# A three-layer network in one kernel: the last two slots of each stage done row tile by row tile, with the first tile's norm between

## The edit

The last two `wide` slots of every stage (`na`, `nb`) are no longer done one after the other. A new `border` does both slots' quarters of row tile 0, then those of row tile 1, with tile 0's norm listed among the latter, and tile 1's sum and square behind. `first_unit` then begins with tile 0 of the next unit, and tile 1's transposes stand between its halves. The feed-forward stages now use `first_unit` for their first unit too, in rows: ScalarE copies both row tiles' sums from the banks (`up_copy`), and TensorE turns them with 8 transposes into banks 4 and 5 (`up_turn`), where the rest of the stage reads them.

```diff
         self.units.append((self.slot, banks, m))
         ns = [self.next_slot(), self.next_slot()]
         self.crossed.add(ns[0])
-        for si, tt in ((0, 0), (1, 0), (0, 1), (1, 1)):
+        self.add("tok", u, 0, 0, 0)
+        self.add("tok", u, 0, 0, 1)
+        self.add("tok", u, 1, 0, 0)
+        self.second_tile(m, 0)
+        self.add("tok", u, 1, 0, 1)
+        self.second_tile(m, 2)
+        for si in range(2):
             for half in range(2):
-                self.add("tok", u, si, tt, half)
-                if tt == 1 and half == 1:
+                self.add("tok", u, si, 1, half)
+                if half == 1:
                     self.split(ns[si] + RING)
-                if tt == 1:
-                    self.pump()
-            if tt == 0:
-                self.second_tile(m, 2 * si)
+                self.pump()
         return u
+
+    def prepare(self):
+        if self.late:
+            self.hurry()
+
+    def border(self, ka, ca, kb, cb, ready=lambda: None):
+
+
+        m = self.norms
+        self.norms += 1
+        more = m < 6
+        na = self.next_slot()
+        self.crossed.add(na)
+        self.ends.append(na)
+
+        def quarter(n, tt, hf):
+            self.add("wide", n, tt, hf, *((ka, self.at[ca]) if n == na else (kb, self.at[cb])), False, n != na, "x")
+        for hf in range(2):
+            quarter(na, 0, hf)
+            self.pump()
+        ready()
+        nb = self.next_slot()
+        for hf in range(2):
+            quarter(nb, 0, hf)
+            self.pump(hf == 0)
+            self.add("residual", m, 0, hf)
+            if more:
+                self.add("square", m, 0, hf)
+        if more:
+            self.add("root", m, 0)
+            self.add("scale", m, 0, 0)
+            self.add("scale", m, 0, 1)
+        quarter(na, 1, 0)
+        quarter(na, 1, 1)
+        self.split(na + RING)
+        self.prepare()
+        quarter(nb, 1, 0)
+        self.add("residual", m, 1, 0)
+        if more:
+            for ci in range(4):
+                self.add("high", m, 0, ci)
+                if ci < 2:
+                    self.add("low", m, 0, ci)
+                if ci == 1:
+                    self.add("square", m, 1, 0)
+        quarter(nb, 1, 1)
+        self.split(nb + RING)
+        self.add("residual", m, 1, 1)
+        if more:
+            self.add("square", m, 1, 1)
+            self.add("low", m, 0, 2)
+            self.add("low", m, 0, 3)
+            self.add("root", m, 1)
+            self.prepare()
+            self.add("scale", m, 1, 0)
+            self.add("scale", m, 1, 1)
+
+    def summed(self, m, q):
+
+        return 4 * self.ends[m - 1] + (3, 4, 7, 8)[q]
...
-        for i in range(4):
+        for i in range(2):
             self.until((a.name, i))
-            self.wide(2 * i, self.at[a.name, i], i == 0, i == 3, "x")
+            self.wide(2 * i, self.at[a.name, i], i == 0, False, "x")
+        self.until((a.name, 2))
+        self.border(4, (a.name, 2), 6, (a.name, 3), lambda: self.until((a.name, 3)))
         self.drain()
...
     def ffn(self, f, m):
-        self.norm()
-
         def rows(i):
             for part in range(5 if f.conv else 4):
                 self.add(("up0", "up1", "up2", "up3", "up4")[part if f.conv or not part else part + 1], f, i)
@@ -485,22 +546,33 @@
                     self.over.add((f.name, i))
                 yield
 
-        for i in range(13):
+        def turned_rows():
+            self.add("up_copy", f, 1)
+            yield
+            self.add("up_turn", f)
+            yield from rows(0)
+
+        f.units[0] = self.first_unit(m, (0, 1))
+        self.add("up_copy", f, 0)
+        f.chunks[0] = self.chunk((f.name, 0))
+        self.hiq.append(turned_rows())
+        for i in range(1, 12):
             if i < 11:
                 f.units[i] = self.unit(m, (4 + 2 * (i % 2), 5 + 2 * (i % 2)), True)
                 f.chunks[i] = self.chunk((f.name, i))
                 g = rows(i)
                 next(g)
                 self.hiq.append(g)
-            if i > 1:
-                d = i - 2
+            d = i - 2
+            if 0 <= d < 9:
                 self.until((f.name, d))
-                self.wide((2 * d) % 8, f.chunks[d], d == 0, d == 10, "x")
+                self.wide((2 * d) % 8, f.chunks[d], d == 0, False, "x")
                 f.freed[d] = self.slot
+        self.until((f.name, 9))
+        self.border(2, (f.name, 9), 4, (f.name, 10), lambda: self.until((f.name, 10)))
...
-        for i in range(4):
-            self.wide(2 * i, ks[i], i == 0, i == 3, "x")
+        for i in range(2):
+            self.wide(2 * i, ks[i], i == 0, False, "x")
             if i == 0:
                 for j in range(2, 4):
                     self.add("m_turn", c, j, self.pt(("m", j)), ks[j])
+        self.border(4, ("merged", 2), 6, ("merged", 3))
...
+def up_sums(K, f, i):
+
+    if i == 0:
+        return K.bank[4:6], (K.S["turned"], f.m // 2 + 1)
+    return [K.bank[b] for b in K.sched.units[f.units[i]][1]], (K.S["slot"], unit_end(K, f.units[i]))
...
+    def up_copy(f, tt):
+        W.wait_ge(S["slot"], 4 * sched.units[f.units[0]][0] + 4 * tt + 4)
+        s.activation(f.rows[:, tt, :], K.bank[tt], ACT.Copy).then_inc(S["rows"], 1)
...
-            W.wait_ge(S["slot"], 4 * sched.ends[m - 1] + 2 * tt + hf + 1)
+            W.wait_ge(S["slot"], sched.summed(m, 2 * tt + hf))
...
+    def up_copy(f, tt):
+        read[tt] = [(S["rows"], 2 * (f.m // 2) + tt + 1)]
+
+    def up_turn(f):
+
+        W.wait_ge(S["rows"], 2 * (f.m // 2) + 2)
+        claim(4, 5)
+        for n in range(4):
+            for tt in range(2):
+                o = (n % 2) * SEQ + tt * P
+                t = pe.transpose(K.bank[4 + n // 2][:, o:o + P], f.rows[:, tt, n * P:n * P + P], K.ident)
+        t.then_inc(S["turned"], 1)
```

More of the change, by code:

```diff
@@ L192, in constants @@
     }
-PREP = 1
 WAITS = ((4, 1), (6, 1))
@@ L368, in wide @@
         n = self.next_slot()
-        if last and emptied == "x":
-            self.ends.append(n)
         for tt in range(2):
@@ L375, in wide @@
                     self.split(n + RING)
-                self.pump(not last or 2 * tt + hf < PREP)
+                self.pump()
     def attention(self, a, hg, ready, values, finish):
@@ L408, in mixer @@
         ng, nT = a.ng, a.nT
-        self.norm(between, True)
+        if m == 0:
+            self.norm(between, True)
         turned, vals, units = [], [0, 0], qk_units(ng)
@@ L494, in ffn @@
                 self.hiq.append(g)
-            if i > 1:
-                d = i - 2
+            d = i - 2
+            if 0 <= d < 9:
                 self.until((f.name, d))
-                self.wide((2 * d) % 8, f.chunks[d], d == 0, d == 10, "x")
+                self.wide((2 * d) % 8, f.chunks[d], d == 0, False, "x")
                 f.freed[d] = self.slot
+        self.until((f.name, 9))
+        self.border(2, (f.name, 9), 4, (f.name, 10), lambda: self.until((f.name, 10)))
     def third(self, c, m):
         a = c.band
-        self.norm(split=True)
         pair, silu, out = [0], [], self.over
@@ L673, in third @@
         self.add("merged", c)
-        ks = [self.chunk(("m", j)) for j in range(4)]
+        ks = [self.chunk(("merged", j)) for j in range(4)]
         for j in range(2):
             self.add("m_turn", c, j, self.pt(("m", j)), ks[j])
-        for i in range(4):
-            self.wide(2 * i, ks[i], i == 0, i == 3, "x")
+        for i in range(2):
+            self.wide(2 * i, ks[i], i == 0, False, "x")
             if i == 0:
@@ L877, in ffn_views @@
     f.name, f.m, f.conv, f.cw = name, m, cw is not None, cw
+    f.rows = by2(K.arena[:, 2048:3072])
     f.Y = [K.arena[:, 1024 * i:1024 * i + 1024].rearrange("p (n t) -> p n t", n=4) for i in range(2)]
@@ L896, in build @@
                                    "hi", "lo", "slot", "pt", "rot", "nt", "xnew", "sqd", "root", "pow", "scaled", "xh", "xl", "hh", "hl",
-                                   "cv", "tapped", "fsilu", "fmul", "v_own")}
+                                   "cv", "tapped", "fsilu", "fmul", "v_own", "rows", "turned")}
         K.x = sb("x", [P, 2, D])
@@ L929, in build @@
         s.ffn(FC, 5)
-        for tt in range(2):
-            for hf in range(2):
-                s.add("residual", 6, tt, hf)
         assert s.slot == len(slots), (s.slot, len(slots))
@@ L1213, in turned_high @@
         s.activation(K.HH[:, base:base + 2, :], K.bank[6 + p % 2].rearrange("p (k t) -> p k t", k=2), ACT.Copy).then_inc(S["hh"], 1)
+    def up_copy(f, tt):
+        W.wait_ge(S["slot"], 4 * sched.units[f.units[0]][0] + 4 * tt + 4)
+        s.activation(f.rows[:, tt, :], K.bank[tt], ACT.Copy).then_inc(S["rows"], 1)
     def up0(f, i):
         y = f.Y[i % 2]
-        W.wait_ge(S["slot"], unit_end(K, f.units[i]))
+        banks, done = up_sums(K, f, i)
+        W.wait_ge(*done)
         if i >= 2:
             W.wait_ge(S["hl"], f.chunks[i - 2] + 1)
```

(19 more changed lines are left out.)

## The program it belongs to

```python
def rmsnorm(x, gain):
    xf = x.astype(jnp.float32)
    y = xf * lax.rsqrt(jnp.mean(xf * xf, axis=-1, keepdims=True) + RMS_EPS)
    return (y * gain.astype(jnp.float32)).astype(x.dtype)

# first_block, DEPTH = 2 layers
        hn = rmsnorm(x, attn_norm[i])
        x = x + mixer(hn, ...)            # dilated attention (3 groups), then causal attention
        hn = rmsnorm(x, ffn_norm[i])
        x = x + conv_ffn(hn, ffn_w_up[i], ffn_conv_w[i], ffn_conv_b[i], ffn_w_down[i])

# second_block, one layer
        h = rms_norm(x, attn_norm[l])
        proj = h @ w_in[l]
        ...
        merged = gates[:, :, 0] * (y_dn @ w_branch_dn[l]) + gates[:, :, 1] * (y_swa @ w_branch_swa[l])
        x = x + merged @ w_out[l]
        h2 = rms_norm(x, ffn_norm[l])
        x = x + (jax.nn.silu(h2 @ w_gate[l]) * (h2 @ w_up[l])) @ w_down[l]
```

## Where the time went without the edit

| what | value |
|---|---|
| time, median of 3 | 1349.09 us |
| profiled execution: time, span | 1350.08 us, 1348.3 us |
| TensorE matmul busy (PE) | 1289.1 us, 96% |
| TensorE weight load busy (PEld) | 1123.2 us, 83% |
| VectorE, ScalarE, GpSimd busy | 836.1, 668.1, 172.3 us |
| PE's share of the chain that ended last | 87% |
| PE waiting for `L1410`, the norm's scaling | 18.2 us in 13 waits, the longest 9.5 us, before the first matmul |
| mean granted clock | 0.982 |

### One profiled run, no edit

The page is one execution under the profiler, slowest core; times in us unless marked ns, Lnnn a source line. Parts: engine busy times, 40 slices in busy tenths (PEclk is TensorE's granted clock), DMA queues, the critical chain, the costliest instruction groups (busy, mean ns, idle before and its releaser), DMA issues.

```text
span 1348.3 us, 19431 instructions
## 1 busy us (share of the span) xinstructions
PE 1289.1 (96%) x7834; PEld 1123.2 (83%) x7834; DVE 836.1 (62%) x1432; ACT 668.1 (50%) x1086; POOL 172.3 (13%) x228
## 2 busy tenths in 40 slices
PE   6999999998899999999989999999988999999998
PEld 5878788787699999877769999977877877899997
DVE  5475646755367666766566666675778456654443
ACT  5444444444255555555555555565863334544442
POOL 0062204521000000032100000011026000000000
PEclk9999999999699999999999999999999999899999
DMA  6642325322035455453224555446232124355551
GB/s 253 218 158 92 126 94 184 121 103 95 31 126 188 184 184 186 174 187 121 99 94 141 207 188 185 171 170 233 95 125 95 63 94 182 133 185 188 188 188 63
DMA packets 27977, 199.20 MB, mean 148 GB/s; under 512 B 3104, under 2 KB 3120, under 8 KB 4592
## 3 DMA queue, kind: packets, MB, share of 16 engines
q1 hardware_dynamic: 26928, 192.98, 39.6%
q0 software_dynamic: 816, 4.68, 0.9%
q10 hardware_dynamic: 144, 0.30, 0.1%
HBM read 195.33 MB, written 2.62 MB: 147 GB/s over the span
## 4 chain that ended last, share of the span: by engine, by line
PE 87%; DVE 6%; ACT 4%; POOL 2%; issue 1%; DMA 0%; POOLq 0%; DVEq 0%; ACTq 0%
PE ps L1881 30%; PE ps L1863 22%; PE ps L1896 18%; PE ps L1928 4%; PE ps L1955 3%; PE ps L2056 2%; PE ps L1941 2%; DVE wl L1390 2%; ACT wh L1143 1%; PE ps L1916 1%; POOL small L1001 1%; PE ps L1843 1%; DVE arena L1648 1%; POOL arena L1027 1%; ACT arena L1151 1%
## 5 line engine op out<-in xcount | busy, mean ns | idle before, releaser
L1143 ACT ACTIVATE wh<-raw 128x1024 fp32r<-128x1024 f32 (+1 forms) x366 | 374.2, 1050 | 308.6 <-PE ps L1881 187.4
L1390 DVE TENSOR_TENSOR wl<-raw,wh 128x1024 fp32r<-128x1024 f32 (+1 forms) x366 | 439.4, 1226 | 95.5 <-ACT wh L1143 95.5
L1001 POOL TENSOR_TENSOR small<-small,keep 128x16 f32<-128x16 f32 (+2 forms) x36 | 72.3, 2010 | 913.1 <-DVE small L1403 533.2
L1881 PE MATMUL ps<-XH,wh 128*128 128x256 f32 x1152 | 188.9, 287 | 0.0
L1881 PE MATMUL ps<-XL,wh 128*128 128x256 f32 x1152 | 186.3, 284 | 0.0
L1881 PE MATMUL ps<-XH,wl 128*128 128x256 f32 x1152 | 185.9, 284 | 0.0
L1881 PEld LDWEIGHTS ps<-XH,wh 128*128 128x128 f32 x1152 | 162.5, 194 | 5.2 <-issue 3.1
L1881 PEld LDWEIGHTS ps<-XL,wh 128*128 128x128 f32 x1152 | 160.3, 194 | 0.0
L1881 PEld LDWEIGHTS ps<-XH,wl 128*128 128x128 f32 x1152 | 159.8, 193 | 0.0
L1863 PE MATMUL ps<-wh,XL 128*128 128x512 f32 (+1 forms) x496 | 148.3, 402 | 0.3 <-DVE XL L1418 0.3
L1863 PE MATMUL ps<-wh,XH 128*128 128x512 f32 (+1 forms) x496 | 141.0, 406 | 3.6 <-ACT wh L1143 3.5
(11 more groups left out here) (202 smaller groups left out, 1343.1 us busy)
## 6 DMA issues: line engine op xcount, KB each, us to landing
raw<-in_w SPq DMA_DIRECT2D x181, 1024.0 KB, 4.9
scr<-arena POOLq DMA_DIRECT2D x1, 1536.0 KB, 8.6
raw<-in_w SPq DMA_DIRECT2D x2, 528.0 KB, 3.6
x<-in_x SPq DMA_DIRECT2D x2, 512.0 KB, 4.9
arena<-scr POOLq DMA_DIRECT2D x1, 1024.0 KB, 6.4
out<-x SPq DMA_DIRECT2D x2, 512.0 KB, 2.6
arena<-in_c POOLq DMA_DIRECT2D x1, 908.0 KB, 5.1
arena<-in_a POOLq DMA_DIRECT2D x1, 800.0 KB, 4.9
```

The source lines that it names most:

```text
L1001: return g.tensor_tensor(v, v, K.kt["mhalf"][:, 0:n], ALU.pow)
L1143: s.activation(K.wh[n % RING][:, o], K.raw[n % RAW][:, o], ACT.Copy).then_inc(S["hi"], 1)
L1390: v.tensor_tensor(K.wl[n % RING][:, o], K.raw[n % RAW][:, o], K.wh[n % RING][:, o].bitcast(F32), ALU.subtract).then_inc(S["lo"], 1)
L1881: e = pe.matmul(o, wt[:, j, cols], xa[:, 4 * si + j, :], start=i == 0 and si == 0 and nt % 2 == 0, stop=i == 11 and si == 1, skip_group_ch ...
```

## On the chip

The kernel needs nearly the same time, 0.45% more.

The changed kernel takes 1355.17 us (median of 6 runs, 1353.1 to 1360.59) beside 1350.28 us for the kernel before (6 runs on the same chips). The ratio is 1.0045, 95% interval 1.0025 to 1.0065: slower by 3 to 9 us. The prediction was 1343.1 us.

What follows compares the result with a forecast made beforehand. TensorE was taken to bound the kernel on either side of the stage ends, waiting for the norm between. Gains of 14.2 us less costs of 8.2 us gave 6.0 us net: 1343.1 us, range 1336 to 1351.

Steps and rivals of the forecast that it cites:

- 3.2 us of waiting: Entering each feed-forward stage, TensorE waits 3.2 us of the 5.8 us before the projection; 3 x 3.2 us to be gained.
- slow start: First 288 projection matmuls of feed-forward entries run 1.2 us long in the mean; 3.0 of 3.6 us over three gained.
- turning: Eight more transposes per feed-forward stage, given back: 3.3 us.
- cover: At five borders the norm is imperfectly hidden, as ScalarE and VectorE must also split the next weights: 5 x 0.6 us lost.
- The attention's tail: End of the two attention stages, which two quarters of summing no longer fill: 2 x 0.5 us lost.
- Mixer entries: Leaving a feed-forward stage, 0.8 us of the 2.1 us gap is waiting; 2 x 0.8 us to be gained.
- strongest way to the other side: Later weight-slot release queues splits and copies; TensorE stalls 2 to 3 us more per five borders, clock falls as before: 1353.5 us.

## Looking back

### Why the prediction was wrong

**The main cause of the measured outcome.** The prediction counted on some 2 us net at each of the three borders into feed-forward stages and on no loss at the two into mixers. One border paid, the one behind the third mixer, with 5.0 us. The change made the kernel slower because it disturbed the third mixer, a stage whose code it hardly touches: with the border in front of it, that stage lost 9.5 us in the trace. Two changed orders are behind about half of that. The third mixer's 908 KB table is issued by GpSimd behind the root of the second row tile, and that root came 1.6 us later; VectorE's first steps on the table took 2.85 instead of 0.28 us, TensorE's wait behind them 3.8 instead of 1.7. And slots of weights were now prepared without the old limit, so that one more half split stood on VectorE ahead of the merging of the branches; TensorE waited 2.2 instead of 0.2 us there. With the two attention borders put back and these two orders left as the change made them the kernel took 1353.82 us (before: 1349.55); with the two orders also put right, 1348.77 us on the same chip. That is 5.0 us, about the whole loss of the changed kernel (4.9 us by its medians, 6 by its ratio). The rest of the 9.5 us is some 2 us that the border in front of the third mixer costs with its table early, and some 2.6 us by which a kernel with the same steps was faster behind the second unit (183.0 against 185.6 us, with a higher clock).

**"The change puts the first tile's norm under the remaining quarters; 3.2 us of waiting and 1.0 of slow start gained per feed-forward entry": right as a mechanism.** In the trace after, TensorE goes from summing to the first feed-forward projection without a wait, but for one of 0.40 us behind its start; before, 5.8 us lay between the two. With the change at the third mixer's end alone the kernel took 1345.38 us instead of 1348.92, and the stretch around that border 53.8 instead of 58.8 us. Net of turning and cover the forecast was about 2.5 us for it; it was 5.0. In 1152 to 1168 us the clock stayed at 1.00 instead of 0.79 and TensorE was busy 15.59 instead of 14.35 us. By my estimate from these rows the clock is worth 3.4 us there (0.21 of 16 us of work at full speed), more than the 1.0 us of slow start in the sum. The 3.2 us of waiting were read too high: the waits in that entry are 0.38 and 1.94 us, since the last eight transposes took 2.18 us and not twice 0.66.

**"The attention's tail, which two quarters no longer fill, 2 x 0.5 us": this term was mis-sized.** It measured 2.5 and 2.6 us. With that move alone in the kernel before, the next stage began its long run at 375.67 instead of 373.13 us. The tail is a chain of scores, exponentials and turned blocks, in which TensorE has to wait again and again. Two quarters of summing take 2.7 us (5.47 us for the four of a slot), so what they cost behind the tail is nearly their full time, and in it they were nearly free. The granted clock was also lower: 0.67 in 324 to 340 us, before 1.00. Each of the two attention borders gains about what its tail costs and hands it back: with both put back the kernel's ratio to the one before was 1.0035, with them 1.0045. By the chains the gain is 2.8 and 2.2 us (100.0 us with the tail alone moved and 97.2 with the whole change, from the last pieces of the first attention to the first feed-forward stage's first sum; 69.5 and 67.3 at the second). The sum gave no row for its 0.5 us.

**"Mixer entries, 2 x 0.8 us gained; imperfect cover 0.6": wrong, and the step that failed most.** The second mixer's entry lost 0.4 us (161.3 instead of 160.9 us from the first feed-forward stage's first sum to it, in all five kernels with the new border there), the third mixer's 2.1 us with its table early and 3.3 to 4.8 with it late (181.1 and 182.3 to 183.8 instead of 179.0). The sum took the stages to be unchanged beyond their first matmul. It listed what TensorE waits for at the border and not what else hangs on the norm: GpSimd's table transfer stands behind the norm's second root. The strongest way to the other side that was named, stalls of 2 to 3 us at each border by queued splits and copies, did not happen: the waits for splits that the change added are 0.6 us or less each. By its own terms, added to the forecast, it comes to 1356 to 1361 us (10 to 15 us of stalls and the 3.0 us of slow starts), not 1353.5; that 1353.5 lies near the measured 1355.17 is luck.

**The limit on preparing weights** is a line of the change that the diff above leaves out, and no term of the sum was about it. Put back alone, it makes the stretch from the first branch slot to behind the merging 31.33 us, as before, instead of 33.31; in two other kernels without it that stretch took 34.7 and 34.8 us. In the time of the whole kernel (1353.25 us beside 1348.92) its 2 us did not show against the scatter.

**What stays open.** With both orders right and the attention borders put back, 447.8 us pass between the second and the third feed-forward stage's first sums; with the third border alone changed it is 445.5. The difference lies at the start of the third mixer, where the clock was at 0.79 in 916 to 932 us (before 0.89). Why it falls further there wasn't tried. How much of the late table's cost is waiting is open too: in one kernel with it late the transfer landed in 5.1 instead of 6.4 us and VectorE's step took 0.88 us, yet the second unit came later still, with the clock at 0.58. The changed kernel with only the two orders put right, all borders kept, was not run.

### What to carry to other kernels

Before moving a border, list for every engine's queue what stands behind the steps that move, transfers above all: a table that hangs on a late step of a norm should be issued by its real condition. Work that fills the waits of a latency-bound tail was worth nearly its full time here (2.5 of 2.7 us); weigh that before taking it out to cover a wait elsewhere. A border is worth changing one at a time: of five, one paid 5 us, two paid nothing, two lost 0.4 and 2 us, and a removed limit cost 2 us in a place that has nothing to do with borders.

### What the runs showed of the hardware

TensorE's clock fell to 1.2 GHz in a stretch in which the engine was busy 14.7 of 16 us (324 to 340 us): with the two quarters in the tail it was 0.94 to 1.00 there (four kernels), without them 0.66 to 0.68 (three; in a fourth, whose clock had been at 0.79 in the window ahead, 0.85), at the same busy time. Busy time by itself doesn't tell what the clock will do, since work at the lower clock counts as more of it.

The Trainium skill, "TensorE: Matmul & The Clock Gate", section "A second HAM failure mode: psum-queue depth-cycling", tells of another kernel in which short pauses between groups of matmuls make the clock go up and down. The traces agree in part: from 324 to 358 us no single wait of TensorE is over 0.8 us, and the clock still fell. But it did not go up and down there; it was at 0.50 to 0.51 from 340 to 356 us.

Where the clock falls isn't fixed by the list of steps. Two kernels with the same list up to the third mixer's first branch slot had 0.89 and 1.00 in 948 to 964 us, and took 368.0 and 365.3 us from the second feed-forward stage's first sum to that slot. In 596 to 612 us the clock was 1.00 in the kernel before and 0.89 in the kernel with only the third border changed, whose list up to there is the same; that stretch (to the second attention's filling) took 107.0 instead of 105.5 us. The two kernels with the attention borders put back had 0.89 there as well, so this second difference may belong to the kernel and not to the single execution. The window of the kernel with only the third border changed:

```profile
596.00:612.00 16.00, 13.67 (x57) 9.20 (x56) 10.35 (x25) 8.36 (x20) 7.56 (x10) 0.89 0.30 100
```

So two profiled executions can differ by 2 to 3 us from this alone, about as much as the parts of this change are worth, and a lag between two traces is to be traced to a wait before it is believed.
